# Own-token products on eight cores: two halves of the outputs in the column halves of TensorE, transposes in place of folds, 31 landing slots

## The edit

- In a tile of a token stage the two column halves now get the same chunk of the contraction and two different halves of the outputs. A group is 1024 outputs; `band_q`, `band_out` and `ffn_down1` are one group each, `ffn_up1` is five groups of 1024 and a last one of 512, taken as two halves of 256 columns. The weights are laid out on the host to match.
- ScalarE evicts a bank in parts of 256 columns, and two transposes turn each part; the `fold` products are gone. The turned parts go through four PSUM banks instead of two, and the readers (`bq`, the residual, the gate) go by parts. A stage of one group is turned wholly at its end.
- The landing slots of the token stages grow from 27 to 31. The four new ones (`raw_hidden`) lie in the low halves of the MLP's hidden operand, and their first loads wait for the end of `ffn_down0` (the first tile of `band_k` in the count) instead of the end of `band_v`. To make room, three attention buffers move.

```diff
@@ -75,7 +75,7 @@
 B_ROWS = MID // 2
 GLR_AT = 32
 
-RAW_RING, LATE_RING, TOKEN_RING = 6, 19, 27
+RAW_RING, LATE_RING, TOKEN_RING = 6, 19, 31
 RING = 4
 TILE = 8 * P
 HI_AHEAD, AHEAD = 3, 2
@@ -92,8 +92,8 @@
           ("mlp_up0", 16, 16), ("mlp_down0", 16, 8), ("mlp_up1", 16, 16), ("mlp_down1", 16, 8),
           ("conv_in", 16, 16), ("conv_out", 8, 8),
           ("ffn_up0", 44, 44), ("ffn_down0", FFN_TILES, 8),
-          ("band_k", 2, 2), ("band_v", 2, 2), ("band_q", 8, 2), ("band_out", 8, 2),
-          ("ffn_up1", 44, 11), ("ffn_down1", FFN_TILES, 2)]
+          ("band_k", 2, 2), ("band_v", 2, 2), ("band_q", 8, 1), ("band_out", 8, 1),
+          ("ffn_up1", 44, 6), ("ffn_down1", FFN_TILES, 1)]
 
 TOKEN_STAGES = ("band_q", "band_out", "ffn_up1", "ffn_down1")
 
@@ -112,7 +112,21 @@
 OUT_N = {s[0]: s[2] for s in STAGES}
 OUT0 = running(2)
 GROUP0 = {n: OUT0[n] - OUT0[TOKEN_STAGES[0]] for n in TOKEN_STAGES}
-GROUP_TILES = {n: TILE_N[n] // OUT_N[n] for n in TOKEN_STAGES}
+GROUPS = [(n, g) for n in TOKEN_STAGES for g in range(OUT_N[n])]
+
+
+def group_tiles(name, g):
+    first = 8 * g
+    return first, min(first + 8, TILE_N[name]) if name == "ffn_up1" else TILE_N[name]
+
+
+def group_columns(name, g):
+    first, last = group_tiles(name, g)
+    return BANK if last - first >= 8 else BANK // 2
+
+
+GROUP_PARTS = [group_columns(n, g) // (BANK // 2) for n, g in GROUPS]
+PART0 = [sum(GROUP_PARTS[:i]) for i in range(len(GROUPS) + 1)]
 
 
 LATE = TILE0["ffn_up0"]
@@ -161,6 +175,7 @@
 
 ATT = {"fox": (0, 16, 8), "x": (16, 4, 1)}
 ATT_G0 = {"fox": 0, "x": 2}
+HIDDEN_SLOTS = 4
 OWN_Q, OWN_FFN = 0, 2
 BAND_U0, BAND_UNITS = 20, B_HEADS // 2
 PV_STEP = 3
...
...
@@ -463,8 +475,10 @@
         last_slots = LATE_RING - RAW_RING - 2 * 4
         assert MID_SIZE + 4 * last_slots * TILE <= 4 * 2 * KC * CTX
         more.append(place("raw_last", [P, last_slots, TILE], F32, a_at + MID_SIZE)[0])
+        more.append(place("raw_hidden", [P, HIDDEN_SLOTS, TILE], F32, hl_at)[0])
         more.append(place("raw_token", [P, 2 * RING, TILE], F32, w_hi_at)[0])
-        counts = (RAW_RING, 4, 4, last_slots, 2 * RING)
+        counts = (RAW_RING, 4, 4, last_slots, HIDDEN_SLOTS, 2 * RING)
+        assert 4 * HIDDEN_SLOTS * TILE <= LATE_AT
         assert sum(counts) == TOKEN_RING
         slots = [ring[:, i, :] for ring, n in zip([raw] + more, counts) for i in range(n)]
 
@@ -484,10 +498,10 @@
 
 
         TOK_BANK = (0, 1)
-        TURN_BANK = (2, 3)
-
-        def turned_group(t, first=0, n=GROUP_N):
-            return ps[:, TURN_BANK[t % 2], first * OWN:(first + n) * OWN].rearrange("p (c q) -> p c q", q=OWN)
+        TURN_BANK = (2, 3, 4, 5)
+
+        def turned_part(part):
+            return ps[:, TURN_BANK[part % 4], 0:GROUP_N * OWN].rearrange("p (c q) -> p c q", q=OWN)
 
         def o_bank(kind, g):
             return O_BANK[g % 2] if kind == "x" else O_BANK[0]
@@ -628,9 +642,12 @@
                     elif BEFORE[t] is not None:
 
                         sp.wait_ge(w_lo_ready, BEFORE[t] + 1)
+                    elif t >= TOKEN + LATE_RING + HIDDEN_SLOTS:
+
+                        sp.wait_ge(tile_used, TOKEN)
                     elif t >= TOKEN:
 
-                        sp.wait_ge(tile_used, TOKEN)
+                        sp.wait_ge(tile_used, TILE0["band_k"])
                     elif t >= LATE:
 
                         sp.wait_ge(tile_used, LATE)
@@ -745,37 +762,42 @@
 
             def token_groups(name, x, ready):
 
-                per = GROUP_TILES[name]
                 for g in range(OUT_N[name]):
                     group = GROUP0[name] + g
+                    first, last = group_tiles(name, g)
+                    n = group_columns(name, g)
+                    per = TILE // (2 * n)
                     if group >= 2:
 
-                        pe.wait_ge(tok_read, group - 1)
-                    for j in range(per):
-                        t = TILE0[name] + per * g + j
+                        pe.wait_ge(tok_read, PART0[group - 1])
+                    for j in range(first, last):
+                        t = TILE0[name] + j
                         pe.wait_ge(raw_in[raw_slot(t)], 16 * NTH[t])
-                        for e in range(2):
-                            c = 2 * j + e
+                        for k in range(per):
+                            c = per * (j - first) + k
                             if g == 0:
                                 ready(c)
-                            ins = mm(ps[OWN * e:OWN * (e + 1), TOK_BANK[group % 2], :], x[:, c, :],
-                                     raw_tile(t)[:, e * BANK:(e + 1) * BANK], start=j == 0, stop=j == per - 1,
-                                     skip_group_check=True)
+                            for e in range(2):
+                                ins = mm(ps[OWN * e:OWN * (e + 1), TOK_BANK[group % 2], 0:n], x[:, c, :],
+                                         raw_tile(t)[:, (2 * k + e) * n:(2 * k + e + 1) * n], start=c == 0,
+                                         stop=c == per * (last - first) - 1, skip_group_check=True)
                         ins.then_inc(tile_used, 1)
-                        if j == 1 and g >= 1:
+                        if j == first + 1 and g >= 1:
                             turn_group(group - 1)
                 turn_group(group)
 
             def turn_group(group):
 
-                pe.wait_ge(tok_read, group + 1)
-                if group >= 2:
-
-                    pe.wait_ge(turn_read, group - 1)
-                for i in range(GROUP_N):
-                    ins = mm(ps[:, TURN_BANK[group % 2], i * OWN:(i + 1) * OWN], tok_sb[:, group % 2, i * P:(i + 1) * P],
-                             c_("fold", OWN), start=True, stop=True)
-                ins.then_inc(tok_turned, 1)
+                for i in range(GROUP_PARTS[group]):
+                    part = PART0[group] + i
+                    pe.wait_ge(tok_read, part + 1)
+                    if part >= 4:
+
+                        pe.wait_ge(turn_read, part - 3)
+                    for b in range(2):
+                        ins = nc.tensor.transpose(ps[:, TURN_BANK[part % 4], b * P:(b + 1) * P],
+                                                  tok_sb[:, group % 2, (2 * i + b) * P:(2 * i + b + 1) * P], ident)
+                    ins.then_inc(tok_turned, 1)
 
             def stat_own(c0):
 
@@ -1193,7 +1215,7 @@
                 pe.wait_ge(own_ready, OWN_FFN + c // GROUP_N + 1)
 
             def hidden_chunk_ready(c):
-                pe.wait_ge(turn_read, GROUP0["ffn_up1"] + c // 2 + 1)
+                pe.wait_ge(turn_read, PART0[GROUP0["ffn_up1"]] + c // 2 + 1)
 
             stat_of_squares(0, by_partition=True)
             token_groups("ffn_up1", x_own, own_chunk_ready)
@@ -1269,11 +1291,13 @@
             def read_group(name, g, scale):
 
                 group = GROUP0[name] + g
-                act.wait_ge(tile_used, TILE0[name] + GROUP_TILES[name] * (g + 1))
+                act.wait_ge(tile_used, TILE0[name] + group_tiles(name, g)[1])
                 if group >= 2:
 
-                    act.wait_ge(tok_turned, group - 1)
-                A_(tok_sb[:, group % 2, :], ps[:, TOK_BANK[group % 2], :], ACT.Copy, scale=scale).then_inc(tok_read, 1)
+                    act.wait_ge(tok_turned, PART0[group - 1])
+                for i in range(GROUP_PARTS[group]):
+                    half = slice(i * BANK // 2, (i + 1) * BANK // 2)
+                    A_(tok_sb[:, group % 2, half], ps[:, TOK_BANK[group % 2], half], ACT.Copy, scale=scale).then_inc(tok_read, 1)
 
             def read_groups(name, scale):
                 for g in range(OUT_N[name]):
@@ -1281,8 +1305,8 @@
 
             def own_residual(name):
 
-                for g in range(OUT_N[name]):
-                    act.wait_ge(turn_read, GROUP0[name] + g + 1)
+                for g in range(2):
+                    act.wait_ge(turn_read, PART0[GROUP0[name]] + g + 1)
                     chunks = range(g * GROUP_N, (g + 1) * GROUP_N)
                     A_(sq[:, g, 0:GROUP_N * OWN].rearrange("p (c q) -> p c q", q=OWN), h[:, chunks[0]:chunks[-1] + 1, O0:CTX],
                        ACT.Square).then_inc(own_square, 1)
@@ -1584,12 +1608,13 @@
             act.wait_ge(act_step, me.n)
 
             def gate_group(g):
-                act.wait_ge(tok_turned, GROUP0["ffn_up1"] + g + 1)
-                if g >= 1:
-
-                    act.wait_ge(turn_read, GROUP0["ffn_up1"] + g)
-                A_(tmp[:, 1, 0:2 * OWN], turned_group(GROUP0["ffn_up1"] + g, 0, 2).rearrange("p c q -> p (c q)"),
-                   ACT.Silu).then_inc(gate_silu_ready, 1)
+                for part in range(PART0[GROUP0["ffn_up1"] + g], PART0[GROUP0["ffn_up1"] + g + 1]):
+                    act.wait_ge(tok_turned, part + 1)
+                    if part > PART0[GROUP0["ffn_up1"]]:
+
+                        act.wait_ge(turn_read, part)
```

(59 more changed lines are left out.)

## The computation

```python
j = l - N_A_LAYERS
q = (rmsnorm(h, norm_mix[l]) @ w_q[j]).reshape(B, S, N_HEADS, HEAD_DIM)       # 1024 x 1024
attn = banded_sink_attention(q, k_shared, v_shared, sinks[j], rel_bias)
h = h + attn @ w_o[j]                                                          # 1024 x 1024
h = h + swiglu_ffn(rmsnorm(h, norm_ffn[l]), ffn_w_up[l], ffn_w_down[l])
...
def swiglu_ffn(x, w_up, w_down):
    gate, up = jnp.split(x @ w_up, 2, axis=-1)                                 # 1024 x 5632
    return (jax.nn.silu(gate) * up) @ w_down                                   # 2816 x 1024
```

## The kernel as it stood

| what | before |
|---|---|
| median of 3 runs | 930.52 us (927.39 to 931.80) |
| the profiled execution: its own time / span of the slowest core | 927.45 us / 925.7 us |
| spans of the 8 cores | 918.2 to 925.7 us |
| PE busy / PEld / DVE / ACT | 94% / 80% / 60% / 48% |
| share of the chain that ended last, PE L761 (token products) / L776 (folds) | 7.5% / 1.7% |
| mean granted clock of the cores | 0.954 to 0.962 |

### Profiler output for the unedited kernel

How to read it: one execution, slowest core, us unless ns; L and a number is a source line. 1 busy time by engine, 2 the same in 40 slices (tenths; PEclk the granted TensorE clock), 3 DMA queues, 4 the chain that set the end, 5 groups by cost and what they waited for, 6 DMA issues and landing times. The chain is left out here.

```text
span 925.7 us, 14816 instructions; the slowest of 8 cores (918.2 to 925.7 us)
## 1 busy us (share of the span) xinstructions
PE 868.6 (94%) x5928; PEld 736.1 (80%) x5928; DVE 555.7 (60%) x987; ACT 448.2 (48%) x816; POOL 10.6 (1%) x17
## 2 busy tenths in 40 slices
PE   3899999989899989999999999987999999989997
PEld 2777777879789789999999988776999999644443
DVE  3545555648766578999888744287777777340001
ACT  4652333437555546654665633476666655132221
POOL 2000100000000000000000000000000000000000
PEclk9999998969999999999999999988999999959999
DMA  8525711315365226776677633119997777579993
GB/s 240 195 92 131 132 46 46 103 35 185 114 207 173 96 88 181 211 218 212 203 218 211 184 125 109 47 46 301 344 316 233 230 241 236 178 265 286 340 325 129
DMA packets 48579, 168.29 MB, mean 182 GB/s; under 512 B 6352, under 2 KB 7584, under 8 KB 48512
## 3 DMA queue, kind: packets, MB, share of 16 engines
q1 hardware_dynamic: 47456, 164.00, 55.8%
q0 software_dynamic: 1056, 3.36, 2.6%
HBM read 165.50 MB, written 1.84 MB: 181 GB/s over the span
## 5 line engine op out<-in xcount | busy, mean ns | idle before, releaser
L1643 DVE TENSOR_TENSOR w_lo<-raw,w_hi 128x1024 fp32r<-128x1024 f32 x177 | 215.0, 1221 | 23.9 <-ACT w_hi L1216 22.0
L1216 ACT ACTIVATE w_hi<-raw 128x1024 fp32r<-128x1024 f32 x177 | 184.6, 1050 | 71.8 <-PE ps L742 38.4
L681 PE MATMUL ps<-h_x,w_hi 128*128 128x448 f32 (+1 forms) x624 | 195.8, 378 | 5.2 <-DVE h_x L2072 3.8
L683 PE MATMUL ps<-h_x,w_lo 128*128 128x224 f32 (+1 forms) x624 | 164.0, 263 | 0.0
L681 PEld LDWEIGHTS ps<-h_x,w_hi 128*128 128x128 f32 x624 | 119.3, 191 | 13.7 <-issue 4.0
L683 PEld LDWEIGHTS ps<-h_x,w_lo 128*128 128x128 f32 x624 | 121.7, 195 | 0.0
L681 PE MATMUL ps<-mid_x,w_hi 128*128 128x384 f32 x352 | 103.4, 367 | 2.2 <-DVE mid_x L2089 2.2
L673 PE MATMUL ps<-a_x,w_hi 128*128 128x224 f32 (+1 forms) x264 | 86.5, 328 | 19.7 <-DVE a_x L1676 15.0
L681 PE MATMUL ps<-a_x,w_hi 128*128 128x448 f32 x320 | 101.2, 376 | 0.0
L683 PE MATMUL ps<-mid_x,w_lo 128*128 128x192 f32 x352 | 89.0, 253 | 0.0
L683 PE MATMUL ps<-a_x,w_lo 128*128 128x224 f32 x320 | 84.2, 263 | 0.0
(11 more groups left out here) (305 smaller groups left out, 1351.0 us busy)
## 6 DMA issues: line engine op xcount, KB each, us to landing
raw<-in_weights SPq DMA_DIRECT2D x195, 512.0 KB, 4.5
raw_more<-in_weights SPq DMA_DIRECT2D x56, 512.0 KB, 9.1
raw_last<-in_weights SPq DMA_DIRECT2D x30, 512.0 KB, 12.0
raw_token<-in_weights SPq DMA_DIRECT2D x24, 512.0 KB, 10.7
h<-in_x_f SPq DMA_DIRECT2D x8, 256.0 KB, 8.6
band_bias<-bias_rows POOLq DMA_DIRECT2D x1, 1536.0 KB, 18.6
mem_f<-in_mem_f SPq DMA_DIRECT2D x1, 1024.0 KB, 7.5
bias<-band_bias POOLq DMA_DIRECT2D x2, 384.0 KB, 5.7
```

Of the source, the lines that this page charges most:

```text
L681: mm(ps[:, o % 4, 0:2 * n].rearrange("p (a n) -> p a n", a=2), w_hi[:, t % RING, s], both(k), start=first, stop=False, skip_group_check=True)
L683: return mm(ps[:, o % 4, 0:n], w_lo[:, t % RING, s], x_hi[:, k, c0:c0 + n], start=False, stop=last, skip_group_check=True)
L1216: A_(w_hi[:, t % RING, :], raw_tile(t), ACT.Copy).then_inc(w_hi_ready, 1)
L1643: V.tensor_tensor(w_lo[:, t % RING, :], raw_tile(t), f32(w_hi[:, t % RING, :]), ALU.subtract)\
```

## Measured

New time over old: 0.9885, so faster.

The changed kernel takes 918.45 us (median of 4 runs, 917.25 to 921.17) against 929.72 us before (4 runs): the ratio is 0.9885, with a 95% interval of 0.9868 to 0.9901, so 11.3 us less.

A forecast was written before the change was run, and what follows sets the result against it. TensorE was taken to set the time, with transfers nearly binding at the end. Savings of 12.5 us less 1 us for the transfers left 11.5 us, giving 919 us, between 915 and 924.

The forecast's parts named there:

- a sum of 12.5 us saved on TensorE: Token stages: 10.5 us in mid-stream, about 1.1 us after ffn_up1, 0.6 us at the very end, 0.3 us after band_out.
- two terms at the stage ends: End of band_q, claimed to gain nothing, and the very end of the kernel, claimed to save 0.6 us.
- 0.15 us each from eight transposes in 1.2 us: Price of a plain transpose on TensorE at full clock; 20 of them in mid-stream were put at 3.0 us.
- From 850 us on the chain is products and folds alone.: Chain of waits from 850 us: four tiles take 3.58 us of products, then a fold of 1.03 to 1.04 us.
- The products stay as many and as wide.: Token stages: products unchanged in number and width; only 17 folds of eight instructions go and 34 transposes come.
- 1.04 + 0.3: band_out: a mid-stream fold of 1.04 us gone, plus 0.3 us from halved evictions and transposes at its end.
- 10.4 - 3.0 + 1.1 = 8.5: ffn_up1: folds gone, less 3.0 us for 20 transposes, plus about 1.1 us from halved evictions and transposes at its end.
- band_q gains nothing at its end.: End of band_q: no saving, since eight bq operations now stand there instead of four.
- 0.6 us at the very end: Kernel end: one eviction and a fold of 1.1 us become evictions and transposes of halves, saving 0.6 us.
- The four new slots start four loads in the idle stretch after ffn_down0.: 780 to 800 us, DMA share 0.55: four early loads take about 6.3 us of transfers off the last stretch.
- The two limits lie within about 1 us.: Last stretch: TensorE and transfers bind nearly together, so 1 us comes off the gain, leaving 11.5 us.
- The way to the other side: Early tiles gain nothing and transfers bind, with low-clock transposes and new eviction waits: about 930 us; no separate chance given.

## Review

### Why the prediction was right: a sum of folds, and a ring that had to keep up

The prediction was 919 us, by a sum of 12.5 us saved on TensorE less 1 us for transfers that nearly bind; measured were 918.45 us, 11.3 us less than before. The mechanism is the one that was forecast. That the number fits to 0.6 us is luck in part: two terms at the stage ends missed by 0.4 and 0.6 us, and savings that weren't in the sum made up for them.

**The main cause.** TensorE sets the time of the four own-token stages, and the 17 folds stood in its stream. A fold of eight instructions took 1.03 to 1.04 us for 512 outputs; the turn that replaces it takes 0.59 us for 1024. With three of the four products of each fold left out and nothing else changed, the kernel took 922.59 us, ratio 0.9912 to the kernel before, and the time from the first own-token product to the end fell from 125.5 to 119.4 us, where transfers stopped it. With four more landing slots as well it was 112.9 us on the four undisturbed cores, which took 125.8 us before (1.7 us of this was a lower clock at one place, see the last section). The change as a whole brought it to 114.7 us.

A transpose is hardly cheaper than one instruction of a fold: on core 4 after the change the transposes of a turn start every 0.109 to 0.110 us, on core 7 before the instructions of a fold every 0.111 to 0.112 us. What the change saves is their number: for 1024 outputs 16 instructions in two interruptions have become four in one.

The Trainium skill, in "TensorE: Matmul & The Clock Gate", Part 4: PE-mode transpose, gives about 275 ns for a transpose in one kernel's context. The trace agrees for the single record, with a median of 273 ns, but the records overlap, so four of them take 0.59 us. The forecast took 0.15 us each from eight transposes in 1.2 us; these stood in two groups of four, and so do the new ones, so the price fitted.

**"From 850 us on the chain is products and folds alone."** Nearly: two evictions stand in it too (0.70 and 0.61 us). The sum did price them, at the stage ends.

**"The products stay as many and as wide."** Right but for the last group of ffn_up1, where 32 instructions of half width replace 16; the last 16 of them take 1.90 us, as eight wide ones did before (1.89 us). In mid-stream 32 instructions take 7.02 us, against twice 3.58 us for 16. The missing 0.14 us is what one interruption more costs, in the folds' kernel as in the transposes': the first instruction of a turn starts 0.52 us after the last product's, where products otherwise follow after 0.42 to 0.43 us, and the second pair of products behind it after 0.47 us. It was not in the sum, and five times it gives 0.7 us in ffn_up1.

**The sum by stages.** With the transfers out of the way (ffn_down1 tiles loaded by half) the own-token stages took 112.3 us, 13.2 us less than before; forecast were 12.5 us. As changed they took 10.8 us less, against a forecast of 11.5 us. The parts were less exact than the total:

| us saved | forecast | measured with half loads | measured as changed |
|---|---|---|---|
| band_q and attention | 1.04 | 0.62 | 0.64 |
| band_out | 1.04 + 0.3 | 1.27 | 0.84 |
| ffn_up1 | 10.4 - 3.0 + 1.1 = 8.5 | 10.08 | 9.57 |
| ffn_down1 | 1.04 | 1.19 | -0.09 |
| the end | 0.6 | -0.01 | -0.14 |

ffn_up1 gained more by the 0.7 us of interruptions and by the clock: before, the first 24 instructions of the stage took 6.90 us on six cores and 5.20 us on two, which is 1.3 us in the mean of the eight; in the run with half loads one core lost 1.7 us there (0.2 us in the mean).

**A step that missed: "band_q gains nothing at its end."** It lost 0.4 us there. With the fold in the middle gone, its products ran through in 7.09 us instead of 8.27 us, 1.04 us for the fold and 0.14 us for the interruption. But from the last product to the last `bq` operation it took 3.53 us instead of 3.13 us on every core, since eight of these operations now stand behind the last product, where before four did.

**The step that missed most: 0.6 us at the very end.** Eviction and turn did become shorter, from 0.61 and 1.12 us to 0.39 and 0.45 us. But the last statistic grew. Before, half of its products ran while the other engines worked on the last group; the chain of core 7 before has only eight of its instructions:

```profile
919.36 0.43 ACT sq L1287
919.78 0.04 issue
919.83 1.12 PE ps L798 x8
```

Now that ffn_down1 is a single group, both halves of the squares come at the end, and all 16 instructions stand in the chain, here on core 7 after the change:

```profile
903.49 0.42 ACT sq L1311
903.91 0.04 issue
903.96 2.01 PE ps L820 x16
```

2.01 us instead of 1.12 us eats the gain: from the last eviction to the end both kernels took 8.6 us on this core. The forecast had counted this cost of a single group only for band_q. With one fold product left and groups of 512 the same stretch took 7.88 us. In the mean of the eight cores the changed kernel's end is 0.14 us longer than before: on cores 0 and 4 the last statistic ran in part at a lower granted clock (0.70 from 909 to 911 us on core 0) and took about 0.5 us more.

**"The four new slots start four loads in the idle stretch after ffn_down0."** Half right. The loads are issued in order, and the seven ahead of them wait for the weights' split (DVE `w_lo`); the queue of core 4 after the change (start us, us, what) shows it:

```profile
781.34 15.99 SPq L654 DMA_DIRECT2D raw_more<-in_weights  x7
797.37 2.87 SPq L654 DMA_DIRECT2D raw_hidden<-in_weights  x4
802.79 5.23 SPq L654 DMA_DIRECT2D raw_token<-in_weights  x8
```

The last product of ffn_down0 ended at 790.7 us, 6.7 us before the first of the four was issued. From 780 to 800 us the cores moved 233 GB/s in the mean against 174 GB/s before, 1.2 MB or 2.2 tiles more; more came in during the attention, from 820 to 830 us, where the cores moved 268 GB/s in the mean against 196 GB/s before, 0.7 MB or 1.4 tiles more, and the DMA share of core 4 rose from 0.79 to 1.01. The amount held all the same. Forecast were 6.3 us; with the slots taken out again the changed kernel took 926.1 us and the own-token stages 121.0 us, 6.3 us more than with them.

**"The two limits lie within about 1 us."** Right; the term of 1 us measured 1.3 us. Half loads made ffn_down1 that much shorter in the mean (20.43 to 19.15 us). The transfers ran at 309 to 354 GB/s in the stretches of 10 us from 850 to 900 us of core 4. The Trainium skill, in "DMA: Bandwidth & Descriptors", Specifications, puts the HBM limit of one core at about 358 GB/s; the trace agrees over 20 us, where core 4 moved 342 GB/s (860 to 880 us), though single stretches of 2 us in the last section show up to 412. At 309 to 354 GB/s a tile of 0.524 MB takes 1.5 to 1.7 us, against 0.88 us for its four instructions on TensorE (7.02 us for 32), so what TensorE saves in these stages has to be paid for by tiles loaded earlier.

**The way to the other side**, that the slots gain nothing and transfers bind, was put at 930 us. The changed kernel with the four slots taken out measured 926.1 us. The forecast of that way was too dark: it added costs of clock and evictions, and the clock fell on two cores of the eight only.

### What to carry to other kernels

Where a stage streams weights with a busy TensorE and a ring filled in advance, price each saving twice: once on TensorE, and once as tiles that must have landed earlier; the slots alone gave nothing here (930.55 us), TensorE's saving without them less than half of it (926.1 us, against 930.57 us of the kernel before beside it), both together 11.3 us. Small products that stand between the groups of a long stream are worth their full time as long as the transfers keep up, and so is the interruption (0.14 us for each one more). Count their instructions: an instruction of a fold and a transpose cost nearly the same here. Before merging groups look at what the earlier group's tail was hiding: here half of a statistic, 0.9 us, came into the open.

### What the runs showed of the hardware

The clock of TensorE moved single stages by more than some terms of the sum. On cores 5 and 7 of the changed kernel the first 40 instructions of ffn_up1 took 11.57 and 11.56 us, on the other six 8.64 us. Stretches of 2 us of core 7 after the change (length, busy us of PE, PEld, DVE, ACT and POOL with their instructions, granted clock, DMA share, GB/s):

```profile
834.00:836.00 2.00, 0.97 (x13) 0.66 (x14) 1.15 (x3) 0.98 (x3) 0.00 (x0) 1.00 0.93 358
836.00:838.00 2.00, 1.84 (x32) 1.44 (x30) 0.46 (x2) 0.78 (x3) 0.00 (x0) 0.62 1.03 412
838.00:840.00 2.00, 2.00 (x6) 0.47 (x4) 0.00 (x0) 0.10 (x1) 0.00 (x0) 0.50 0.99 375
840.00:842.00 2.00, 2.00 (x8) 0.71 (x6) 0.00 (x0) 0.00 (x0) 0.00 (x0) 0.50 0.74 152
...
844.00:846.00 2.00, 2.00 (x12) 0.60 (x10) 0.00 (x0) 0.00 (x0) 0.00 (x0) 1.00 0.99 326
```

TensorE was busy for 0.97 of 2 us at the end of band_out, and then the granted clock fell from 1.00 (2.4 GHz) to 0.50 (1.2 GHz) and was back at 1.00 from 844 us on. Core 4 had a like pause and kept 1.00:

```profile
842.00:844.00 2.00, 1.51 (x10) 0.40 (x4) 0.16 (x1) 0.66 (x2) 0.00 (x0) 1.00 1.00 328
844.00:846.00 2.00, 1.15 (x33) 0.99 (x32) 1.45 (x4) 0.83 (x2) 0.00 (x0) 1.00 1.03 406
```

In the run with half loads both of those cores kept it (42.6 us for ffn_up1 instead of 45.6 us). In the kernel before it fell at this place on six cores of eight and cost 1.7 us each, in the changed kernel on two and cost 2.9 us each: 1.3 and 0.7 us in the mean, so about 0.5 us of the 10.8 us is the clock's.

It isn't the same cores from one profile to the next (5 and 7 in the changed kernel, 1 and 3 in it without the four slots). But the kernels differ in how often it happens: with full folds 10 of 16 cores lost it here (two profiles), with one fold product none of 16 (two profiles), with transposes 5 of 32 (four profiles). Whether a shorter turn at the end of band_out helps to keep the clock isn't shown; no run changed that turn alone. A difference of a few microseconds on one core says nothing before the others have been looked at.

band_out itself starts at a granted clock of 0.50 on every core, and where in the stage the clock comes back differs: in the changed kernel the stage took from 11.8 us (core 3) to 13.5 us (cores 5 and 7).
